# Moving 96 modulation tiles into the pauses between projections, and the tails' transpositions out of them

## The chip, the cores and the metric

One core of a Trainium2 chip runs the whole step. The metric is the device time in microseconds, the median of several executions.

## The reference, cut to what matters

Four layers, each a token mixer and a feed-forward mixer, on 576 tokens (512 of a prompt, 64 of eight sampled sequences). Every sub-layer is wrapped in two norms and is modulated by shift, scale and gate, which come from a product of the conditions of nine sequences with `ada_w` (1024 x 6144 in each layer).

```python
mods = einsum('bd,lde->lbe', silu(c), ada_w) + ada_b[:, None]      # per layer, 6 parts of 1024
for i in range(4):
    sh1, sc1, g1, sh2, sc2, g2 = split(mods[i], 6)
    u = rmsnorm(x, norm_g[i, 0]) * (1 + sc1) + sh1
    o = mixer[i % 3](u)             # short conv, stick-breaking attention, RWKV-7, short conv
    x = x + g1 * rmsnorm(o, norm_g[i, 1])
    u = rmsnorm(x, norm_g[i, 2]) * (1 + sc2) + sh2
    gate, up = split(u @ f_w_gu[i], 2)                             # 1024 -> 2 x 2816
    gate_c, ffn_rows = causal_dwconv(gate, state_ffn_conv[i], f_conv[i])
    o = (silu(gate_c) * up) @ f_w_down[i]
    x = x + g2 * rmsnorm(o, norm_g[i, 3])
# the last two rows of each convolution's input are outputs too (conv_a_*, ffn_conv_*)
```

## The kernel before

Activations lie as features x tokens. Every weight tile (128 outputs, 512 KB) is read into one of four `raw` buffers in the order of a list (`ring`), split by ScalarE and VectorE into a high and a low part (`SH`, `SL`), and multiplied in three passes, 48 matmuls a tile. The tiles of `ada_w` go through the same four buffers and are multiplied as they are (`modulation`, 8 records); 8 of them make one of the three parts of a half (a half is one sub-layer), and in the list they stand behind the weight tiles of a projection, about one behind each. After each `out` and `down` projection there is a pause: root and reciprocal of the sums of squares, `spread_roots`, the post norm and residual on VectorE, squares of the new `X` on ScalarE with their sums on TensorE, a second root, and the pre norm, behind which the next stage's `first_pair` begins. In the pause TensorE also transposes the convolution's last rows (`TL`, to be written out) and the next convolution's taps and state rows (`srow`), each batch copied out by ScalarE through the one bank `TR`.

Of the kernel before, what the change touches and what calls it, by code (L numbers as in the profile page):

```python
# [5 lines left out]
F32 = mybir.dt.float32  # L6
# [4 lines left out]
P = 128  # L11
# [3 lines left out]
KT = D // P  # L15
# [7 lines left out]
F = 2816  # L23
# [76 lines left out]
def trunk_program(nc, x, o, depth=DEPTH):  # L100

    ctx = ExitStack()
    with ctx:
# [32 lines left out]
        yrow = sb("yrow", [P, 5, D], F32, h_at)  # L136
        rout = sb("rout", [HIST * NSEQ, F], F32, h_at)
        srow = sb("srow", [3 + NB * HIST, F], F32, h_end - 4 * F)
# [290 lines left out]
        class Stage:  # L429
# [4 lines left out]
            def __init__(s, name, layer, n, body, src, per_tile=1, groups=(), tiles=None):  # L434
                s.name, s.layer, s.n, s.body, s.src, s.per_tile, s.groups = name, layer, n, body, src, per_tile, groups
                s.tiles = tiles or n * body // per_tile

            def after(s, c):

                first = {0: 0, 1: 0, 2: 2}.get(c, c + 1)  # L440
                return s.ada[first:first + (0, 2, 2)[c] if c < 3 else first + 1]

            def ended(s, c):

                return [a // KT for a in s.after(c) if a % KT == KT - 1] if c >= 0 else []

# [33 lines left out]
        ring, slot_of = [], []  # L480
        for s in plan:
            s.ada = list(range(KT * len(GROUPS), KT * (len(GROUPS) + len(s.groups))))
            GROUPS += s.groups
            s.m0, s.t0, s.n0, s.cv0, s.mix0 = m, t, len(ring), cv, mix
            for c in range(s.n * s.body):
                slot_of.append(len(ring))
                ring.append((s, c, None))
                ring += [(s, c, a) for a in s.after(c)]
            m += s.n * s.body
            t += s.tiles  # L490
            cv += {"in": KT, "gu": FT}.get(s.name, 0)
            mix += {"in": KT, "gu": FT, "qkv": KT, "g2": KT}.get(s.name, 0)
            s.m1, s.t1, s.cv1, s.mix1 = m, t, cv, mix
# [28 lines left out]

        block = ctx.enter_context(nc.Block())
# [28 lines left out]
        def _(pe):  # L554
# [557 lines left out]
            for s in plan:  # L1112
# [23 lines left out]
                if s.name in ("out", "down"):  # L1136
# [3 lines left out]


                    for c in range(tiles * s.n):
                        tile(s, c, None, hi, lo, parts,
                             lambda k: pe.wait_ge(mix_ready, s.mix0 - (FT if s.name == "down" else KT) + k + 1) if c == 0 else None,
                             lambda q: modulations(s, s.per_tile * c + q))
                        if c:
                            sum_squares(c - 1)
                    sum_squares(KT - 1)
                    spread_roots()
                    turns_left = []  # L1150
                    if s.name == "out":
                        if s.layer % 3 == 0:
                            pe.wait_ge(tail_ready, s.cv0)
                            for g in range(2):
                                turns_left.append(([TL[:, 4 * g + q, :] for q in range(4)], P, HIST * NSEQ, P))
                        pe.wait_ge(rows_in, 32 * (s.layer + 1))
                        turns_left.append(([srow[:, g * P:(g + 1) * P] for g in range(FT)], 3 + NB * HIST, P, 3 + NB * HIST))
                    else:
                        pe.wait_ge(tail_ready, s.cv0)
                        for g in range(0, FT, 4):  # L1160
                            turns_left.append(([TL[:, q, :] for q in range(g, min(g + 4, FT))], P, HIST * NSEQ, P))
                    nxt = plan[plan.index(s) + 1] if s.m1 < SLOTS else None
                    if nxt is None:
                        for srcs, r, c, w in turns_left:
                            transposes(srcs, r, c, w)
                        pe.wait_ge(x_ready, NU * 2 * depth)
# [5 lines left out]
                    else:  # L1172
                        for srcs, r, c, w in turns_left[:3]:
                            transposes(srcs, r, c, w)
                        for k in range(KT):
                            sum_squares(k)
                            for srcs, r, c, w in turns_left[3 + k:4 + k]:
                                transposes(srcs, r, c, w)
                        spread_roots()


        @block.scalar
        def _(act):
# [45 lines left out]

            def squares(between):  # L1230


                for step in between[:3]:
                    step()
                for k in range(KT):
                    act.wait_ge(x_ready, NU * count["x"] + unit_of[k] + 1)
                    square(X[:, k, :])
                    for step in between[3 + k:4 + k]:
                        step()
                count["x"] += 1  # L1240
                root()
# [82 lines left out]
            def project(s):  # L1324
                count["xf"] = 0
                act.wait_ge(sq_used, count["sq"])
                act.wait_ge(rows_out, 16 * count["rows"])
                for g in range(2):
# [147 lines left out]
            for s in plan:  # L1476
                if s.name in ("in", "gu"):
                    act.wait_ge(sq_used, count["sq"])
                    if due(16 * count["rows"]):
                        act.wait_ge(rows_out, 16 * count["rows"])  # L1480
                if s.name == "in":
# [34 lines left out]
                if s.name == "qkv":  # L1516
                    act.wait_ge(rows_out, 16 * count["rows"])
                    for c in range(s.n * s.body):
# [11 lines left out]
                if s.name in ("out", "down"):  # L1530
                    act.wait_ge(tail_ready, s.cv0)
                    act.preload_act_table_set("sqrt_and_others")
                    for c in range(s.n * s.body):
                        ahead(s, c, None)
                        if c % s.per_tile == s.per_tile - 1:
# [3 lines left out]
                            square(tile_ps(t))  # L1539
                            copy(halves_of(O[:, e, :]), tile_ps(t)).then_inc(tile_free[t.mod(2)], 1)  # L1540
                    root()
                    bank = ps[0:HIST * NSEQ, TR, :]
                    between = []
                    if s.name == "out":
                        if s.layer % 3 == 0:
                            for g in range(2):
                                between.append(lambda g=g: turned(rout[:, 512 * g:512 * (g + 1)], bank))
                            count["rows"] += 2
                        between.append(lambda: turned(ST[:], ps[:, TR, 0:FT * (3 + NB * HIST)].rearrange("p (g c) -> p g c", g=FT)))
                    else:  # L1550
                        for g in range(0, FT, 4):
                            w = min(4, FT - g) * P
                            between.append(lambda g=g, w=w: turned(rout[:, g * P:g * P + w], bank[:, 0:w]))
                        count["rows"] += 2
                    if s.m1 < SLOTS:
                        nxt = plan[plan.index(s) + 1]
                        squares(between)
                        act.wait_ge(mod_ready, GROUPS.index((count["half"], 0)) + 1)
                        pre_norm(nxt.name != "rwkv")
                    else:  # L1560
                        for step in between:
                            step()
                        act.wait_ge(rows_out, 16 * count["rows"])
                        for g in range(5):
# [6 lines left out]
        def _(dve):  # L1571
            count = dict(seq=0, ss=0, u=0, group=0, tiles=0, x=0)

# [80 lines left out]
            def pre_norm(half, split=True):  # L1654
# [3 lines left out]
                if due(count["x"]):  # L1658
                    dve.wait_ge(x_ready, NU * count["x"])
                us, uh, ul = deep(samples(Uf)), samples(Uh).bitcast(F32), samples(Ul)  # L1660

# [371 lines left out]
            for s in plan:  # L2033
# [63 lines left out]
                if s.name in ("out", "down"):  # L2097
                    half = 2 * s.layer + (s.name == "down")
                    for c in range(s.n * s.body):
                        ahead(s, c, None)  # L2100
# [7 lines left out]
                    if s.name == "out":  # L2108
                        if s.layer % 3 == 2:
                            dve.wait_ge(x_back, 16)  # L2110
                        post_norm()
                        pre_norm(2 * s.layer + 1)
                    else:
                        post_norm()
                        if s.m1 < SLOTS:
                            pre_norm(2 * s.layer + 2, plan[plan.index(s) + 1].name != "rwkv")


        @block.gpsimd
        def _(pool):  # L2120
# [216 lines left out]
            for s in plan:  # L2337
# [28 lines left out]
                if s.name == "out":  # L2366
                    l = s.layer
                    pool.wait_ge(main_used, s.m1)
                    pool.dma_start(srow[0:3, :], x["f_conv"][l]).then_inc(rows_in, 16)
# [45 lines left out]
```

## Time and profile before

| | before |
|---|---|
| median of 3 runs | 3985.12 us (3981.05 to 3988.99) |
| profiled execution: its time, its span | 3974.76 us, 3973.1 us |
| TensorE busy | 3574.2 us (90%) |
| VectorE, ScalarE, GpSimd busy | 1576.0, 1300.0, 411.3 us |
| granted TensorE clock, mean of the span | 0.922 |
| read from HBM | 333.44 MB |
| chain that ended last | PE 82%, DVE 8%, issue 3%, ACT 3% |

Rows below give a start or a busy time in us of the span; "x" counts instructions. The chain is followed back from the last instruction: at each step to what released it.

### The profile page before, as it was taken

What the parts mean: (1) busy time and instruction counts of PE and PEld (TensorE: products, weight loads), DVE (VectorE), ACT (ScalarE), POOL (GpSimd) and SP (SyncE); (2) the same over time, 40 slices, a digit from 0 to 9 for tenths busy, and PEclk for the clock granted to TensorE, in tenths of its full rate; (3) what the DMA queues carried; (4) which work ended last, traced back from release to release, by engine and by line L of the source; (5) the groups of instructions that cost most, each with busy time, mean ns of one, the idle gap of its engine ahead of it and who ended that gap; (6) DMA issues with size and microseconds to landing.
All of it is one profiled execution on the core that took longest, in us unless ns stands there. A gap on an engine that the chain in (4) does not pass through costs nothing.

```text
span 3973.1 us, 76835 instructions
## 1 busy us (share of the span) xinstructions
PE 3574.2 (90%) x33232; PEld 3233.9 (81%) x33232; DVE 1576.0 (40%) x2263; ACT 1300.0 (33%) x2088; POOL 411.3 (10%) x862
## 2 busy tenths in 40 slices
PE   5998999989788789999688789988999989989997
PEld 3997999879336679999477678867999969989996
DVE  1435442231451244432434654454443244354422
ACT  2224442222442234432333322323443222244422
POOL 1000000000452100000000432300000000000000
PEclk9998999989897589999689789988999989989998
DMA  4542224535102212235234100011223535312221
GB/s 161 153 145 69 83 81 125 149 98 154 54 0 91 85 56 79 84 103 153 69 103 115 50 16 15 20 41 56 80 84 99 152 97 147 111 54 84 78 83 46
DMA packets 450251, 350.04 MB, mean 88 GB/s; under 512 B 14652, under 2 KB 417100, under 8 KB 449596
## 3 DMA queue, kind: packets, MB, share of 16 engines
q1 hardware_dynamic: 439776, 308.58, 26.7%
q0 software_dynamic: 9616, 35.34, 2.9%
q8 instruction: 208, 3.41, 0.4%
q10 hardware_dynamic: 608, 2.36, 0.2%
q14 instruction: 43, 0.35, 0.0%
HBM read 333.44 MB, written 12.79 MB: 87 GB/s over the span
## 4 chain that ended last, share of the span: by engine, by line
PE 82%; DVE 8%; issue 3%; ACT 3%; POOL 2%; DMA 2%; POOLq 0%; ACTq 0%; SPq 0%; DVEq 0%
PE ps L572 57%; PE ps L870 6%; PE ps L796 3%; PE ps L638 2%; PE ps L797 2%; PE ps L798 2%; PE ps L667 1%; PE ps L757 1%; PE ps L583 1%; PE ps L719 1%; DVE XMf L1829 1%; PE ps L595 1%; DVE XMl L1833 1%; PE ps L749 1%; ACT SQ L1208 1%
## 5 line engine op out<-in xcount | busy, mean ns | idle before, releaser
L1583 DVE TENSOR_TENSOR SL<-raw,SH 128x1024 fp32r<-128x1024 f32 x408 | 500.2, 1226 | 1611.0 <-ACT SH L1185 1611.0
L1185 ACT ACTIVATE SH<-raw 128x1024 fp32r<-128x1024 f32 x408 | 432.2, 1060 | 1673.2 <-PE ps L572 1287.1
L572 PE MATMUL ps<-Uh,SH 128*128 128x288 f32 x3744 | 808.6, 298 | 3.4 <-DVE GP L2060 1.5
L572 PE MATMUL ps<-Uh,SL 128*128 128x288 f32 x3744 | 801.3, 296 | 0.0
L572 PE MATMUL ps<-Ul,SH 128*128 128x288 f32 x3744 | 801.0, 296 | 0.0
L572 PEld LDWEIGHTS ps<-Uh,SH 128*128 128x128 f32 x3744 | 601.6, 189 | 31.6 <-issue 26.8
L572 PEld LDWEIGHTS ps<-Ul,SH 128*128 128x128 f32 x3744 | 603.0, 189 | 0.0
L572 PEld LDWEIGHTS ps<-Uh,SL 128*128 128x128 f32 x3744 | 603.0, 189 | 0.0
L572 PE MATMUL ps<-Hh,SH 128*128 128x288 f32 x1792 | 394.1, 302 | 5.7 <-DVE SL L1583 3.3
L572 PE MATMUL ps<-Hh,SL 128*128 128x288 f32 x1792 | 384.4, 296 | 0.0
L572 PE MATMUL ps<-Hl,SH 128*128 128x288 f32 x1792 | 384.0, 296 | 0.0
L572 PEld LDWEIGHTS ps<-Hh,SH 128*128 128x128 f32 x1792 | 287.5, 189 | 35.1 <-issue 35.1
L572 PEld LDWEIGHTS ps<-Hl,SH 128*128 128x128 f32 x1792 | 289.3, 189 | 0.0
L572 PEld LDWEIGHTS ps<-Hh,SL 128*128 128x128 f32 x1792 | 289.2, 189 | 0.0
L2152 POOL COPY TL<-GP 128x2 f32 (+1 forms) x104 | 45.6, 438 | 1437.9 <-ACT GP L1185 1067.0
L796 PE MATMUL ps<-XMh,SH 128*128 128x288 f32 x448 | 142.4, 318 | 39.6 <-DVE XMl L1833 39.4
L1733 DVE SCALAR_TENSOR_TENSOR CV<-GP,ST,CV 128x592 f32<-128x592 f32 x176 | 147.0, 835 | 25.6 <-DVE CV L1733 0.6
L797 PE MATMUL ps<-XMl,SH 128*128 128x288 f32 x448 | 137.1, 306 | 0.0
L798 PE MATMUL ps<-XMh,SL 128*128 128x288 f32 x448 | 136.3, 304 | 0.0
L796 PEld LDWEIGHTS ps<-XMh,SH 128*128 128x128 f32 x448 | 88.8, 198 | 54.3 <-issue 44.5
L1185 ACT ACTIVATE Hh<-Hf (+1 forms) x112 | 76.0, 684 | 170.5 <-DVE Hf L2093 108.3
L796 PE MATMUL ps<-Uh,SH 128*128 128x288 f32 x224 | 74.6, 333 | 49.9 <-DVE Ul L1672 25.9
(407 smaller groups left out, 4902.5 us busy)
## 6 DMA issues: line engine op xcount, KB each, us to landing
raw<-in_ada_w SPq DMA_DIRECT2D x176, 512.0 KB, 4.1
raw<-in_f_w_gu SPq DMA_DIRECT2D x176, 512.0 KB, 3.7
raw<-in_f_w_down SPq DMA_DIRECT2D x64, 448.0 KB, 4.9
raw<-in_a_w_in SPq DMA_DIRECT2D x48, 512.0 KB, 5.2
raw<-in_f_w_down SPq DMA_DIRECT2D x32, 512.0 KB, 5.2
raw<-in_b_w_qkv SPq DMA_DIRECT2D x24, 512.0 KB, 5.3
raw<-in_r_w_rkv SPq DMA_DIRECT2D x24, 512.0 KB, 5.3
PRE<-in_ada_w SPq DMA_DIRECT2D x4, 2048.0 KB, 25.2
```

Of the source, the lines that this page charges most:

```text
L572: mm = pe.matmul(ps[:, b + h, 0:TH], w, a[:, k, h * TH:(h + 1) * TH], start=on, stop=off)
L583: mm = pe.matmul(ps[32 * g:32 * g + 32, SS, 0:TQ], ones[:], SQ[:, n % 2, g * TQ:(g + 1) * TQ], start=(k == 0), stop=(k == KT - 1), skip_gr ...
L595: pe.matmul(ps[:, RB, g * TQ:g * TQ + w], pick(g), RC[:, 0:w], start=True, stop=True, skip_group_check=True)
L638: mm = pe.matmul(ps[32 * g:32 * g + 32, ADA, 0:2 * P], CT[:, k, :], src[:, 2 * P * g:2 * P * g + 2 * P], start=(k == 0), stop=(k == KT - 1 ...
L796: pe.matmul(out, wh, hi[:, cols], start=start, stop=False)
L797: pe.matmul(out, wh, lo[:, cols], start=False, stop=False)
L798: return pe.matmul(out, wl, hi[:, cols], start=False, stop=stop)
L870: mm = lambda out, l, r, start=False: pe.matmul(out, l, r, start=start, stop=True, skip_group_check=True)
L1185: copy = lambda out, in_: act.activation(out, in_, ACT.Copy)
L1583: dve.tensor_tensor(SL[:, m.mod(2)], raw[:, n.mod(4)], SH[:, m.mod(2)].bitcast(F32), ALU.subtract)\
L1733: ins = dve.scalar_tensor_tensor(CV[:, 0:CW], src, w(tap), CV[:, 0:CW], ALU.mult, ALU.add)
L2152: pool.tensor_copy(tl[:, 0:HIST], GP[:, g, NP_TOK:NP_TOK + HIST])
```

## The change

For six stages (`qkv` of layer 1, `rwkv` of layer 2, `in` of layer 3, and `down` of layers 0 to 2), the first 16 of their 24 `ada_w` tiles leave the projection. They stand in the list of reads behind the first two weight tiles of the stage that follows a pause, and are multiplied in that pause: three ahead of the first `spread_roots`, one behind each of the eight sums of squares, five behind the second `spread_roots`. For `down` it is the pause ahead of its `gu`. The eight that remain follow the weight tiles one by one from the third on. The transpositions of `TL` and `srow` are made between the tiles of the `out` or `down` projection before the pause; `srow` is loaded from that projection's first tile on, and `rout` lies in other memory.

```diff
         par = sb("par", [P, D], F32, h_at)
         xrow = sb("xrow", [P, 5, D], F32, h_at + 4 * D)
         yrow = sb("yrow", [P, 5, D], F32, h_at)
-        rout = sb("rout", [HIST * NSEQ, F], F32, h_at)
+        rout = sb("rout", [HIST * NSEQ, F], F32, u_at + KT * ROW)
         srow = sb("srow", [3 + NB * HIST, F], F32, h_end - 4 * F)
         PRE = sb("PRE", [P, 2 * KT, D], F32, h_at + 24 * D)
         raw = sb("raw", [P, 4, KT, P])
...
             def __init__(s, name, layer, n, body, src, per_tile=1, groups=(), tiles=None):
                 s.name, s.layer, s.n, s.body, s.src, s.per_tile, s.groups = name, layer, n, body, src, per_tile, groups
                 s.tiles = tiles or n * body // per_tile
+                s.ada, s.gap, s.lead, s.early = [], [], [], False
 
             def after(s, c):
 
+                if s.early:
+                    return s.ada[c - 2:c - 1] if c > 1 else []
                 first = {0: 0, 1: 0, 2: 2}.get(c, c + 1)
                 return s.ada[first:first + (0, 2, 2)[c] if c < 3 else first + 1]
 
             def ended(s, c):
 
-                return [a // KT for a in s.after(c) if a % KT == KT - 1] if c >= 0 else []
+                return [a // KT for a in s.after(c) if a % KT == KT - 1] if c >= 0 else s.lead if c == -1 else []
 
         def stages_of(l):
             kind, j = l % 3, l // 3
...
         m = t = cv = mix = 0
         GROUPS = [(0, 0), (0, 1)]
         ring, slot_of = [], []
-        for s in plan:
+        for q, s in enumerate(plan):
             s.ada = list(range(KT * len(GROUPS), KT * (len(GROUPS) + len(s.groups))))
             GROUPS += s.groups
-            s.m0, s.t0, s.n0, s.cv0, s.mix0 = m, t, len(ring), cv, mix
+            if q and len(s.groups) == 3:
+                before = plan[q - 1] if s.name == "down" else s
+                before.gap, s.ada, s.early = s.ada[:2 * KT], s.ada[2 * KT:], True
+                s.lead = [before.gap[-1] // KT]
+        for s in plan:
+            s.m0, s.t0, s.n0, s.cv0, s.mix0 = m, t, len(ring) + len(s.gap), cv, mix
+            assert len(s.gap) % 4 == 0
             for c in range(s.n * s.body):
+                if c == 2:
+                    ring += [(s, 1, a) for a in s.gap]
                 slot_of.append(len(ring))
                 ring.append((s, c, None))
                 ring += [(s, c, a) for a in s.after(c)]
...
                     c += 1
 
 
+
+        def tails(s):
+
+
+            if s.name == "down":
+                return {g // 4: [("tail", g, min(g + 4, FT))] for g in range(0, FT, 4)}
+            groups = {4: [("rows", 0, FT)]}
+            if s.layer % 3 == 0:
+                groups.update({g: [("tail", 4 * g, 4 * g + 4)] for g in range(2)})
+            return groups
 
         block = ctx.enter_context(nc.Block())
 
...
                     tiles = s.body // s.per_tile
 
 
+                    groups = tails(s)
                     for c in range(tiles * s.n):
                         tile(s, c, None, hi, lo, parts,
                              lambda k: pe.wait_ge(mix_ready, s.mix0 - (FT if s.name == "down" else KT) + k + 1) if c == 0 else None,
                              lambda q: modulations(s, s.per_tile * c + q))
                         if c:
                             sum_squares(c - 1)
+                        for kind, g0, g1 in groups.get(c, ()):
+                            if kind == "tail":
+                                pe.wait_ge(tail_ready, s.cv0)
+                                transposes([TL[:, q, :] for q in range(g0, g1)], P, HIST * NSEQ, P)
+                            else:
+                                pe.wait_ge(rows_in, 32 * (s.layer + 1))
+                                transposes([srow[:, g * P:(g + 1) * P] for g in range(FT)], 3 + NB * HIST, P, 3 + NB * HIST)
                     sum_squares(KT - 1)
+                    nxt = plan[plan.index(s) + 1] if s.m1 < SLOTS else None
+                    gap = nxt.gap if nxt else []
+                    for a in gap[:3]:
+                        modulation(a)
                     spread_roots()
-                    turns_left = []
-                    if s.name == "out":
-                        if s.layer % 3 == 0:
-                            pe.wait_ge(tail_ready, s.cv0)
-                            for g in range(2):
-                                turns_left.append(([TL[:, 4 * g + q, :] for q in range(4)], P, HIST * NSEQ, P))
-                        pe.wait_ge(rows_in, 32 * (s.layer + 1))
-                        turns_left.append(([srow[:, g * P:(g + 1) * P] for g in range(FT)], 3 + NB * HIST, P, 3 + NB * HIST))
-                    else:
-                        pe.wait_ge(tail_ready, s.cv0)
-                        for g in range(0, FT, 4):
-                            turns_left.append(([TL[:, q, :] for q in range(g, min(g + 4, FT))], P, HIST * NSEQ, P))
-                    nxt = plan[plan.index(s) + 1] if s.m1 < SLOTS else None
                     if nxt is None:
-                        for srcs, r, c, w in turns_left:
-                            transposes(srcs, r, c, w)
                         pe.wait_ge(x_ready, NU * 2 * depth)
                         for g in range(4):
                             for hh in range(2):
...
                         for hh in range(2):
                             transposes([X[:, 4 * hh + q, NP_TOK:T] for q in range(4)], P, NS_TOK, P)
                     else:
-                        for srcs, r, c, w in turns_left[:3]:
-                            transposes(srcs, r, c, w)
                         for k in range(KT):
                             sum_squares(k)
-                            for srcs, r, c, w in turns_left[3 + k:4 + k]:
-                                transposes(srcs, r, c, w)
+                            for a in gap[3 + k:4 + k]:
+                                modulation(a)
                         spread_roots()
+                        if gap:
+                            turn(gap[0] // KT)
+                        for a in gap[3 + KT:]:
+                            modulation(a)
 
 
         @block.scalar
...
                     act.wait_ge(ada_turned, group)
                 copy(MR[:], ps[:, ADA, 0:2 * P]).then_inc(mr_ready, 1)
 
-            def squares(between):
-
-
-                for step in between[:3]:
-                    step()
+            def squares(gap):
+
+
                 for k in range(KT):
                     act.wait_ge(x_ready, NU * count["x"] + unit_of[k] + 1)
                     square(X[:, k, :])
-                    for step in between[3 + k:4 + k]:
-                        step()
+                    if gap and k == 5:
+                        take_rows(gap[0] // KT)
                 count["x"] += 1
                 root()
 
...
             def project(s):
                 count["xf"] = 0
                 act.wait_ge(sq_used, count["sq"])
-                act.wait_ge(rows_out, 16 * count["rows"])
                 for g in range(2):
                     turned(SHR[:, 512 * g:512 * (g + 1)], ps[0:NSEQ, TR, :])
                 for path, c, j, mu, t in lanes():
...
             for s in plan:
                 if s.name in ("in", "gu"):
                     act.wait_ge(sq_used, count["sq"])
-                    if due(16 * count["rows"]):
-                        act.wait_ge(rows_out, 16 * count["rows"])
                 if s.name == "in":
                     def step(c, i, s=s):
                         ahead(s, c, i)
...
                             copy(Hh[:, bass.ds(f, 1), :], Hf[:, bass.ds(f, 1), :]).then_inc(hh_ready, 1)
                     run(act, s, step)
                 if s.name == "qkv":
-                    act.wait_ge(rows_out, 16 * count["rows"])
                     for c in range(s.n * s.body):
                         ahead(s, c, None)
                         t = At(s.t0 + c)
...
                 if s.name in ("out", "down"):
                     act.wait_ge(tail_ready, s.cv0)
                     act.preload_act_table_set("sqrt_and_others")
+                    groups = tails(s)
+                    if due(16 * count["rows"]):
+                        act.wait_ge(rows_out, 16 * count["rows"])
+                    count["rows"] += 2 * (s.name == "down" or s.layer % 3 == 0)
                     for c in range(s.n * s.body):
                         ahead(s, c, None)
                         if c % s.per_tile == s.per_tile - 1:
...
                             act.wait_ge(main_used, s.m0 + c + 1)
                             square(tile_ps(t))
                             copy(halves_of(O[:, e, :]), tile_ps(t)).then_inc(tile_free[t.mod(2)], 1)
+                            for kind, g0, g1 in groups.get(e, ()):
+                                if kind == "tail":
+                                    turned(rout[:, g0 * P:g1 * P], ps[0:HIST * NSEQ, TR, 0:(g1 - g0) * P])
+                                else:
+                                    turned(ST[:], ps[:, TR, 0:FT * (3 + NB * HIST)].rearrange("p (g c) -> p g c", g=FT))
                     root()
-                    bank = ps[0:HIST * NSEQ, TR, :]
-                    between = []
-                    if s.name == "out":
-                        if s.layer % 3 == 0:
-                            for g in range(2):
-                                between.append(lambda g=g: turned(rout[:, 512 * g:512 * (g + 1)], bank))
-                            count["rows"] += 2
-                        between.append(lambda: turned(ST[:], ps[:, TR, 0:FT * (3 + NB * HIST)].rearrange("p (g c) -> p g c", g=FT)))
-                    else:
-                        for g in range(0, FT, 4):
-                            w = min(4, FT - g) * P
-                            between.append(lambda g=g, w=w: turned(rout[:, g * P:g * P + w], bank[:, 0:w]))
-                        count["rows"] += 2
                     if s.m1 < SLOTS:
                         nxt = plan[plan.index(s) + 1]
-                        squares(between)
+                        squares(nxt.gap)
                         act.wait_ge(mod_ready, GROUPS.index((count["half"], 0)) + 1)
                         pre_norm(nxt.name != "rwkv")
                     else:
-                        for step in between:
-                            step()
-                        act.wait_ge(rows_out, 16 * count["rows"])
                         for g in range(5):
                             r = P if g < 4 else NS_TOK
                             for hh in range(2):
...
 
         @block.vector
         def _(dve):
-            count = dict(seq=0, ss=0, u=0, group=0, tiles=0, x=0)
+            count = dict(seq=0, ss=0, u=0, group=0, x=0, rows=0)
 
             def link(ins):
 
...
                     rms()
                 if due(count["x"]):
                     dve.wait_ge(x_ready, NU * count["x"])
+                if due(16 * count["rows"]):
+                    dve.wait_ge(rows_out, 16 * count["rows"])
                 us, uh, ul = deep(samples(Uf)), samples(Uh).bitcast(F32), samples(Ul)
 
                 def scaled(k):
...
                     run(dve, s, step)
                 if s.name in ("out", "down"):
                     half = 2 * s.layer + (s.name == "down")
+                    nxt = plan[plan.index(s) + 1] if s.m1 < SLOTS else None
+                    count["rows"] += 2 * (s.name == "down" or s.layer % 3 == 0)
                     for c in range(s.n * s.body):
                         ahead(s, c, None)
                         if c % s.per_tile == s.per_tile - 1:
...
                     if s.name == "out":
                         if s.layer % 3 == 2:
                             dve.wait_ge(x_back, 16)
-                        post_norm()
-                        pre_norm(2 * s.layer + 1)
-                    else:
-                        post_norm()
-                        if s.m1 < SLOTS:
-                            pre_norm(2 * s.layer + 2, plan[plan.index(s) + 1].name != "rwkv")
+                    post_norm()
+                    if nxt:
+                        pre_norm(half + 1, nxt.name != "rwkv")
+                        if nxt.gap:
+                            take_mods(nxt.gap[0] // KT)
 
 
         @block.gpsimd
...
                     run(pool, s, step, 2)
                 if s.name == "out":
                     l = s.layer
-                    pool.wait_ge(main_used, s.m1)
+                    pool.wait_ge(main_used, s.m0 + 1)
                     pool.dma_start(srow[0:3, :], x["f_conv"][l]).then_inc(rows_in, 16)
                     pool.dma_start(srow[3:, :], x["state_ffn_conv"][l].rearrange("b r f -> (b r) f")).then_inc(rows_in, 16)
                     if l % 3 == 0:
```

## Rows read from the trace of the kernel before

**Rows 1.** Chain of work in order of time: start us, us, what.

```profile
108.19 6.57 PE ps L572 x48
115.34 6.57 PE ps L572 x48
...
354.43 281.02 PE ps L572 x2106
```

**Rows 2.** Timeline of the pause after the first down projection.

```profile
795.48 0.68 ACT L1208 ACTIVATE SQ<-X 128x576 f32<-128x576 f32 x1 [0.35 <-DVE X L1640]
...
799.21 0.71 PE L583 MATMUL ps<-SQ,ones 128*32 128x144 f32 x8 [1.25 <-ACT SQ L1208]
...
808.31 0.38 ACT L1214 ACTIVATE RC<-ps,epsc 128x144 f32<-128x144 f32 x1 [0.83 <-PE ps L583]
...
816.70 0.58 PE L796 MATMUL ps<-Uh,SH 128*128 128x288 f32 x1 [4.32 <-DVE Ul L1672]
```

**Rows 3.** Line 638, modulations at the start: ns min/median/max, first and last start.

```profile
L638 PE MATMUL ps<-PRE,CT x128: 379/379/636, 52.3 to 60.6; 128*32 128x256 f32 x128
```

## The prediction

> Where the change takes work away, TensorE bounds the kernel. In a projection, 2,106 matmuls take 281.02 us, 0.133 us each, so a bare tile of 48 is worth 6.40 us; a tile with one modulation behind it starts 7.15 us after the one before [rows 1]. A modulation therefore costs about 0.75 us there. Six groups of 16, 96 of 176, leave the projections: 72 us. I count 68, since the RWKV stage also waits for others and gives less.
>
> Against that, the tails' and state rows' transpositions now stand in projections. A batch of four took about 1 us at the pause's lower clock; estimated at 0.5 to 0.8 us at full clock, some 32 batches cost 20 us.
>
> In a pause the chain is VectorE, ScalarE and the sums of squares. After the first down projection the squares ran from 795.48 to 808.31 us, because six transpositions were copied out between them, and the first matmul of the next pair came at 816.70 [rows 2]. The 16 modulations are not free there: at the start 16 of them took 8.3 us [rows 3]; eight sit between sums of squares of 0.71 us [rows 2], and only four weight buffers feed them, so late tiles wait for their transfer. I expect the squares to take about 10 us: 2 to 3 us less than before after a down, 2 to 3 us more after an out. The first pair should then find a higher clock and run about 3 us faster. Together the pauses give back about 10 us. Sum: 68 less 20 plus 10, about 58 us.
>
> The strongest way to the other side: the transfers through four buffers and the half clock put each of the 16 modulations on the chain, every pause grows by some 12 us, and six pauses cost 72 us against 48 us net gained, about 4010 us.
>
> I predict 3927 us, range 3900 to 3960; faster by over 0.2% 0.91, within 0.2% 0.04, slower by over 0.2% 0.05.

## The result, and the profile after

The changed kernel took 3926.52 us (median of 4 runs, 3923.55 to 3934.86), the kernel before 3985.51 us in the 4 runs beside them: a ratio of 0.9851, interval 0.9829 to 0.9873, or 59 us.

| | after |
|---|---|
| profiled execution: its time, its span | 3924.92 us, 3923.2 us |
| TensorE busy | 3539.9 us (90%) |
| VectorE, ScalarE, GpSimd busy | 1576.9, 1298.6, 410.5 us |
| granted TensorE clock, mean of the span | 0.932 |
| read from HBM | 333.44 MB |
| chain that ended last | PE 83%, DVE 8%, issue 3%; POOL, ACT and DMA 2% each |

The two profiled spans differ by 49.9 us, less than the medians. Rows of the chain of work after, in order of time (start us, us, what), which answer to [rows 1]:

```profile
109.72 6.57 PE ps L593 x48
116.86 6.57 PE ps L593 x48
...
360.31 275.42 PE ps L593 x2064
...
891.54 83.18 PE ps L593 x624
```

The first two rows are tiles of the first `in`, which the change leaves as it was; they still start 7.14 us apart, with a modulation between them. The third row, a `gu` stage without modulations, takes 0.133 us a matmul as before. New is the last row: 13 tiles of the `qkv` projection run without a break, 83.18 / 13 = 6.40 us each, where there was a modulation behind every one.

Rows of the timeline in the pause after the first down projection, which answer to [rows 2], with the modulations (line 659) and what they waited for:

```profile
791.43 1.26 ACT L1228 ACTIVATE SQ<-X 128x576 f32<-128x576 f32 x2 [7.72 <-DVE X L1647]
792.25 0.71 PE L604 MATMUL ps<-SQ,ones 128*32 128x144 f32 x8 [5.84 <-ACT SQ L1228]
...
797.30 0.64 PE L659 MATMUL ps<-raw,CT 128*32 128x256 f32 x8 [0.17 <-DMA raw<-in_ada_w]
...
800.22 0.64 PE L659 MATMUL ps<-raw,CT 128*32 128x256 f32 x8 [2.04 <-DMA raw<-in_ada_w]
...
801.50 0.64 PE L659 MATMUL ps<-raw,CT 128*32 128x256 f32 x8 [0.39 <-DMA raw<-in_ada_w]
...
802.45 0.38 ACT L1234 ACTIVATE RC<-ps,epsc 128x144 f32<-128x144 f32 x1 [2.92 <-PE ps L604]
...
808.79 0.74 DVE L1681 SCALAR_TENSOR_TENSOR Ul<-Uf,MOD,Uh 128x512 fp32r<-128x512 f32 x1
...
812.24 0.64 PE L659 MATMUL ps<-raw,CT 128*32 128x256 f32 x8 [2.79 <-DMA raw<-in_ada_w]
...
812.81 0.59 PE L817 MATMUL ps<-Uh,SH 128*128 128x288 f32 x1
```

From the first square to the second root are 11.0 us instead of 12.8. But the modulations now wait for their tiles, and the last one, at 812.24, stands right ahead of the first matmul of the pair (the first two weight tiles of the next stage, multiplied together). The operand that this matmul waited for before, the first `Ul`, is done at 809.53 (808.79 + 0.74), 3.3 us ahead of it.

Rows that answer to [rows 3], modulations at the start (ns min/median/max, first and last start), show the same median as before; the row of 16 takes 9.1 us instead of 8.3, with a break of 0.9 us between its two groups of eight:

```profile
L659 PE MATMUL ps<-PRE,CT x128: 379/379/636, 52.5 to 61.6; 128*32 128x256 f32 x128
```

Where the time went, stage by stage, in us. Each stretch is worked out from the trace, from the end of the last matmul of one stage to the first of the next, so all stretches add up to the span; those left out of the table differ by less than 2 us from column to column. The last three columns are the first three experiments below. A pause ends with the first matmul of the pair; a pair ends where the third tile starts, so before, it holds two modulations where the stage is `qkv` or `in`.

| stretch | before | after | transpositions alone | modulations alone | no transfers |
|---|---|---|---|---|---|
| downs of layers 0, 1, 2 | 161.3, 161.5, 161.2 | 151.9, 151.9, 151.9 | 163.6, 162.7, 163.2 | 150.1, 150.0, 150.1 | 151.9, 151.9, 151.9 |
| down of layer 3 | 144.3 | 146.2 | 146.2 | 144.3 | 146.2 |
| `qkv`, second `in` | 158.0, 159.3 | 147.2, 147.2 | 157.8, 158.6 | 147.2, 147.2 | 147.2, 147.2 |
| RWKV projections | 283.4 | 264.0 | 283.6 | 264.0 | 263.3 |
| four outs, sum | 226.8 | 232.7 | 234.3 | 225.7 | 233.6 |
| pauses after out 0, 1, 2 | 28.5, 27.6, 26.5 | 33.5, 32.9, 32.1 | 27.0, 26.5, 27.6 | 32.9, 31.6, 32.3 | 26.5, 25.9, 25.7 |
| pauses after down 0, 1, 2 | 32.1, 46.8, 33.5 | 31.8, 48.7, 32.9 | 28.1, 41.4, 28.0 | 37.0, 53.7, 36.3 | 26.3, 39.8, 26.4 |
| pause after out 3 | 28.0 | 27.4 | 26.4 | 26.4 | 27.6 |
| pairs after out 0, 1, 2 | 16.7, 17.0, 16.8 | 13.9, 15.3, 14.3 | 17.0, 16.8, 17.3 | 14.7, 14.7, 14.9 | 16.7, 16.7, 16.6 |
| pairs after down 0, 2 | 18.6, 18.1 | 14.8, 15.6 | 17.9, 18.4 | 15.3, 15.5 | 16.9, 17.0 |
| attention | 381.6 | 391.4 | 398.3 | 395.7 | 387.2 |
| from the last down to the end | 45.0 | 43.3 | 43.3 | 44.7 | 43.3 |
| span | 3973.1 | 3923.2 | 3986.1 | 3925.7 | 3884.4 |

### The profile page after: what moved, and what is told of

Same layout as the page of the kernel before. It is cut to its first block, busy times and chain, and to the rows that moved or that the text cites. A ratio compares the mean times of both kernels' runs of the same rounds, so it can differ in the third digit from the quotient of the medians.

```text
span 3923.2 us, 76827 instructions
## 1 busy us (share of the span) xinstructions
PE 3539.9 (90%) x33232; PEld 3231.5 (82%) x33232; DVE 1576.9 (40%) x2263; ACT 1298.6 (33%) x2088; POOL 410.5 (10%) x862
## 3 DMA queue, kind: packets, MB, share of 16 engines
HBM read 333.44 MB, written 12.79 MB: 88 GB/s over the span
## 4 chain that ended last, share of the span: by engine, by line
PE 83%; DVE 8%; issue 3%; POOL 2%; ACT 2%; DMA 2%; POOLq 0%; DVEq 0%; ACTq 0%
PE ps L593 58%; PE ps L891 6%; PE ps L817 3%; PE ps L818 2%; PE ps L819 2%; PE ps L659 2%; DMA raw<-in_ada_w 1%; PE ps L688 1%; PE ps L740 1%; PE ps L778 1%; DVE XMf L1838 1%; PE ps L604 1%; DVE XMl L1842 1%; PE ps L770 1%; PE ps L723 1%
## 5 line engine op out<-in xcount | busy, mean ns | idle before, releaser
L593 PE MATMUL ps<-Uh,SH 128*128 128x288 f32 x3744 | 806.1, 297 | 1.5 <-DVE GP L2069 1.1
L593 PEld LDWEIGHTS ps<-Uh,SH 128*128 128x128 f32 x3744 | 602.4, 189 | 18.4 <-issue 16.9
L817 PE MATMUL ps<-XMh,SH 128*128 128x288 f32 x448 | 141.5, 316 | 36.8 <-DVE XMl L1842 36.8
L659 PE MATMUL ps<-raw,CT 128*32 128x256 f32 x1408 | 120.3, 428 | 42.6 <-DMA raw<-in_ada_w 42.4
L817 PEld LDWEIGHTS ps<-XMh,SH 128*128 128x128 f32 x448 | 89.0, 199 | 45.8 <-issue 36.3
```

The costliest lines, as they stand in the source:

```text
L593: mm = pe.matmul(ps[:, b + h, 0:TH], w, a[:, k, h * TH:(h + 1) * TH], start=on, stop=off)
L659: mm = pe.matmul(ps[32 * g:32 * g + 32, ADA, 0:2 * P], CT[:, k, :], src[:, 2 * P * g:2 * P * g + 2 * P], start=(k == 0), stop=(k == KT - 1 ...
L817: pe.matmul(out, wh, hi[:, cols], start=start, stop=False)
```

## The experiments

**Transpositions alone.** The changed kernel, in which no stage gives its modulations to a pause.

```diff
-            if q and len(s.groups) == 3:
+            if False:
```

> The transpositions and the load of the state rows stand where the change put them, but no modulation tile goes into a pause. If the 96 modulations that leave the projections are the gain, almost nothing is left here: the projections grow by about 14 us (the last down projection, which has no modulations, went from 144.30 to 146.23 us, the four out projections by 0.1 to 2.2 us), the three pauses behind a down that is followed by a layer shrink by about 6 us each because the squares no longer wait for copies of rows, the end by 2 us: about 3979 us, 3970 to 3990. If the relief of the pauses is what pays, this alone brings half of the gain or more: 3955 us or less.

Measured: 3983.43 us against 3982.59 us of the kernel before, ratio 1.0, interval 0.9986 to 1.0013. The wait lists of TensorE in the pause after the first down (what waited, for what: us in total, times, longest us), before and here:

```profile
PE ps L583 <- ACT SQ L1208: 7.1, 7, 1.8
PE ps L796 <- DVE Ul L1672: 4.3, 1, 4.3
PE ps L595 <- DVE RC L1600: 3.9, 2, 2.3
PE ps L667 <- ACT rout L1185: 1.4, 2, 0.7
```

```profile
PE ps L604 <- ACT SQ L1228: 8.7, 5, 5.8
PE ps L817 <- DVE Ul L1681: 4.3, 1, 4.3
PE ps L616 <- DVE RC L1607: 3.9, 2, 2.3
```

The wait for the copy of rows is gone, and from the first square to the second root are 7.7 us instead of 12.8. The pauses after downs shrink by 4.0 to 5.5 us (about 6 were expected); of the others three shrink by 1.1 to 1.6 us and one grows by 1.1. The projections pay it back: the four downs grow by about 7 us together and the outs by 7.5. In this half of the change lies none of the gain.

**Modulations alone.** The kernel before, with the list of reads and the modulations of the changed one; the transpositions stay in the pauses.

```diff
...
+                before = plan[q - 1] if s.name == "down" else s
+                before.gap, s.ada, s.early = s.ada[:2 * KT], s.ada[2 * KT:], True
...
+                    for a in gap[:3]:
+                        modulation(a)
                     spread_roots()
                     turns_left = []
...
                                 transposes(srcs, r, c, w)
+                            for a in gap[3 + k:4 + k]:
+                                modulation(a)
                         spread_roots()
+                        if gap:
+                            turn(gap[0] // KT)
+                        for a in gap[3 + KT:]:
+                            modulation(a)
...
```

> The 96 modulations go into the pauses as in the change, the transpositions stay in the pauses as before. If the modulations are the gain and the transpositions hide behind the waits for ada_w tiles, the projections give 70 us and are spared the 14 us of transpositions, and the pauses behind a down grow by a few us against the change: 3915 to 3935 us. If the transpositions had to leave so that the modulations fit, each of the six pauses grows by 5 us or more against the change: 3945 us or more.

Measured: 3922.73 us against 3982.59 us before; ratio 0.9832 with an interval of 0.9799 to 0.9864 (the two medians alone divide to 0.985), which overlaps that of the whole change. The modulations alone carry the gain. The projections are shorter than in the changed kernel (150.0 against 151.9 us a down), the pauses after downs 3.4 to 5.3 us longer, so the transpositions do not hide there; the two cancel. The pauses after outs differ little (1.3 us shorter to 0.2 us longer).

**Pauses without transfers.** The changed kernel, but the modulations of the pauses multiply the tile that the next stage's third product holds ready, and 96 tiles of `ada_w` are not read.

```diff
-            s.m0, s.t0, s.n0, s.cv0, s.mix0 = m, t, len(ring) + len(s.gap), cv, mix
+            s.m0, s.t0, s.n0, s.cv0, s.mix0 = m, t, len(ring), cv, mix
...
-                if c == 2:
-                    ring += [(s, 1, a) for a in s.gap]
...
-            def modulation(a):
+            def modulation(a, held=None):
...
-                    n = ada_slot[a]
+                    n = ada_slot[a] if held is None else slot_of[held.m0 + 2]
...
```

> The changed kernel, but the modulations of the pauses multiply a weight tile that already lies in a buffer (the third tile of the next stage), and their 96 tiles of ada_w are not read: that part of the modulations is left out. If the pauses are as long as they are because TensorE waits for tiles through four buffers, each of the six pauses shrinks by 5 to 6 us (TensorE waited 8 to 11 us in each, part of it beside the pre norm): 3885 to 3900 us. If the modulations' own time at the lower clock, or the chain of VectorE and ScalarE, sets the pause, it hardly moves: 3915 us or more.

Measured: 3894.22 us against 3982.59 us before; ratio 0.9786, interval 0.9758 to 0.9814. TensorE's waits in the pause after the first down, in the changed kernel and here:

```profile
PE ps L604 <- ACT SQ L1228: 7.2, 2, 5.8
PE ps L659 <- DMA raw<-in_ada_w: 7.0, 7, 2.8
PE ps L616 <- DVE RC L1607: 1.0, 2, 0.6
```

```profile
PE ps L602 <- ACT SQ L1226: 7.2, 2, 5.8
PE ps L815 <- DVE Ul L1679: 1.8, 1, 1.8
PE ps L614 <- DVE RC L1605: 1.6, 2, 1.2
PE ps L657 <- ACT MR L1203: 0.3, 1, 0.3
```

All six pauses shrink, by 5.4 to 8.9 us, 41 us together; the five pairs give 10 us of it back. The modulations' own time costs nothing there: with 16 of them and no transfer the pause after the first down is 26.3 us, without any modulation (transpositions alone) 28.1 us, and the other five pauses are shorter with them as well, by 0.5 to 1.8 us.

**The two kernels once more**, unchanged, one execution each, for the attention stage.

> The kernel before once more, for a second profile of its attention stage, whose program the change leaves as it was and which took 381.62 us in the first profile, 391.41 in the changed kernel's and 398.28, 395.73 and 387.18 us in those of the three experiments. If its length is a matter of the clock that each execution happens to be granted, this one differs from 381.62 us by several us. If the change itself lengthens the stage, it is 380 to 383 us again.

> The changed kernel once more, for the same question: by chance of the clock its attention stage differs from 391.41 us by several us, anywhere from 381 to 399; if the change lengthens it, it is 390 to 393 us again. Its pauses and projections should come back within 1 or 2 us.

Measured: 3977.95 us and 3914.78 us. Rows of the attention stage (stretch and its length; busy time of TensorE, its weight loads, VectorE, ScalarE and GpSimd, each with the count of instructions; granted clock, share of the DMA engines, GB/s): the kernel before and before again, after and after again:

```profile
993.25:1374.87 381.62, 301.73 (x1531) 187.01 (x1529) 124.91 (x227) 130.93 (x259) 132.98 (x280) 0.79 0.18 59
```

```profile
994.03:1379.19 385.16, 305.33 (x1531) 188.54 (x1529) 124.78 (x227) 130.85 (x259) 132.56 (x280) 0.78 0.17 58
```

```profile
974.73:1366.13 391.40, 315.77 (x1528) 191.34 (x1529) 125.16 (x225) 131.14 (x259) 132.36 (x280) 0.76 0.17 57
```

```profile
974.52:1361.35 386.83, 306.46 (x1528) 186.46 (x1529) 124.45 (x225) 130.98 (x259) 132.38 (x280) 0.78 0.17 58
```

The same kernel differs by 3.5 and by 4.6 us from one profile to the next, with the granted clock, so a part of the 9.8 us need be no effect of the change. Whether all of it is chance, two profiles each do not settle: the two of the kernel before are the shortest of all seven. The spans of this pair differ by 62.6 us, those of the first by 49.9. The projections came back within half a microsecond, but for the second `in` before (0.8 us); the pauses with modulations within 1.8 us, the pairs behind them within 2.3 us.

## Why the prediction was right

**The main cause.** The gain is the 96 modulations that left the projections, where TensorE works without a pause, for the pauses behind `out` and `down`, in which it has little to do (in the six pauses that took them it stood idle for 12.9 to 27.9 us each before). In the projections each had cost 0.7 to 1.2 us, 76 us together. With them moved alone and the transpositions left in place, the kernel took 3922.73 us against 3982.59 us before; with the transpositions moved alone it took 3983.43 us. The whole change took 3926.52 us against a forecast of 3927, in a range of 3900 to 3960. The main term was right in kind and close in size; that the total came within 1 us is luck, since three misses cancelled, as the sum below shows.

**The cost of a modulation in a projection: right.** It was taken as the distance of two tiles with a modulation between them (7.15 us) less a bare tile (6.40 us), 0.75 us, not as the 0.52 us that one takes at the start, where 16 stand in a row. The three downs lost 11.1 to 11.5 us for 16 modulations in the run without the moved transpositions, 0.7 us each. `qkv` lost 10.8 us for 14 and the second `in` 12.1, about 0.8 us each, and what is left of them is mostly tiles in one stretch. Here a short operation between long products cost more than itself.

**The RWKV stage: undersized.** It was to give less than the others, because TensorE waits there for other engines. Its projections went from 283.4 to 264.0 us, 1.2 us for each of 16 modulations and the most of all stages. Rows of these projections, before and after (stretch and its length; busy time of TensorE, its weight loads, VectorE, ScalarE and GpSimd; granted clock, DMA share, GB/s):

```profile
1954.15:2237.57 283.42, 238.75 (x1638) 219.18 (x1638) 105.74 (x131) 94.67 (x127) 17.80 (x40) 0.87 0.33 95
1941.36:2205.38 264.02, 226.76 (x1508) 215.87 (x1508) 105.52 (x130) 94.29 (x126) 17.72 (x40) 0.87 0.25 71
```

TensorE's busy time fell by 12.0 us, the 0.75 us of each modulation, and its idle time by 7.4 us more: one wait for the low part of a weight tile (`SL`) went from 7.1 to 2.7 us, the waits for the mixed inputs (`XMl`) from 39.4 to 36.8 us together. That the weights come sooner because fewer `ada_w` tiles share their four buffers there fits, but was not tested. All modulations together gave 76 us in the projections, not 68: three downs 34, `qkv` and `in` 23, RWKV 19.

**The transpositions in the projections: right in kind, oversized.** The transpositions that moved in among the tiles of `out` and `down` were put at 20 us, 0.5 to 0.8 us for each of 32 batches. The downs pay 1.9 us each for six batches (the last down, which has no modulations, went from 144.3 to 146.2 us), the outs 5.9 us together: 13 us, about 0.3 us a batch in a down.

**The pauses: the step that failed.** They were to give back about 10 us together. The sums of squares were to take about 10 us in each, 2 to 3 us less than before after a down and 2 to 3 us more after an out, which cancels, and the first two tiles of the next stage (the pair) were to run 3 us faster. From the first square to the second root it took 11.0 to 12.6 us after a down (12.8 before) and 11.6 to 12.7 us after an out (6.9 to 7.7 before). The six pauses grew by 16.9 us together and the five pairs behind them gave 13.4 us back: 3.5 us lost in place of 10 us gained. The end of the kernel gave 1.7 us. What was undersized is the wait for tiles. TensorE waited 5.8 to 10 us for `ada_w` in each of these pauses, 42 us in all. When its modulations multiplied a tile that was there already, the squares took 8.1 to 8.7 us, the six pauses shrank by 41 us, and the kernel took 3894.22 us. A reading was off too: the 12.8 us before were put down to six transpositions copied out between the squares. In the trace three of the copies (791.14, 792.84 and 794.54) start ahead of the first square at 795.48 and three (798.00, 800.91 and 803.39) between them.

How the wait comes about shows in the windows of the pause after the first down (columns as above), changed kernel:

```profile
786.00:790.00 4.00, 0.41 (x5) 0.27 (x3) 3.52 (x5) 0.00 (x0) 0.00 (x0) 0.87 0.99 382
791.00:794.00 3.00, 1.75 (x24) 1.32 (x28) 3.00 (x4) 1.56 (x3) 0.00 (x0) 0.50 0.03 10
797.00:803.00 6.00, 3.01 (x59) 1.41 (x56) 0.33 (x2) 2.17 (x5) 0.00 (x0) 1.00 0.95 342
799.00:803.00 4.00, 2.00 (x36) 0.99 (x40) 0.14 (x1) 0.91 (x2) 0.00 (x0) 1.00 1.01 393
803.00:806.00 3.00, 2.44 (x28) 1.54 (x20) 1.48 (x3) 0.00 (x0) 0.00 (x0) 1.00 0.95 320
```

The three modulations ahead of the first `spread_roots` free three buffers, and the transfers fill them again by about 791. Then they stand still (a share of 0.03 from 791 to 794): all four buffers are full, VectorE (the third busy time) makes the post norm, and nothing frees a buffer before the modulation behind the first sum of squares. From 797 on, the transfers are what is busy: a share of 0.95 at 342 GB/s, and 393 GB/s from 799 to 803. A tile of 512 KB then takes 1.3 to 1.5 us, over twice the 0.64 us that the modulation needs. The Trainium skill ("DMA: Bandwidth & Descriptors", Specifications) puts the limit of HBM for one core at about 358 GB/s. The 393 GB/s of this trace lie above that figure, so it did not bound this stretch.

**The pair behind the pause: right size, half of the reason.** It was to find a higher clock and run 3 us faster. The five pairs ran 1.8 to 3.8 us faster; behind a down, about 1.5 us of that (an estimate: two modulations of 0.75 us) are modulations that used to stand in the pair. Rows of the pair after the first out, before, after, and with the modulations on a tile that was there already:

```profile
337.73:354.33 16.60, 15.07 (x96) 14.52 (x96) 10.31 (x16) 7.34 (x11) 0.48 (x2) 0.83 0.00 1
346.46:360.21 13.75, 13.35 (x100) 12.88 (x96) 8.94 (x15) 6.62 (x10) 0.47 (x2) 1.00 0.49 121
337.82:354.44 16.62, 14.66 (x96) 14.23 (x96) 10.46 (x17) 7.34 (x11) 0.48 (x2) 0.90 0.00 1
```

At a granted clock of 1.00 instead of 0.83, TensorE's own work is 1.7 us shorter (13.35 us against 15.07), as forecast; the other 1.1 us are idle time. The clock did not do it alone: without the transfers it was 0.90, and the pair took 16.6 us, as before. TensorE stood idle there for 2.0 us, for VectorE's pre norm (the second wait below lies ahead of the pair's first matmul):

```profile
PE ps L815 <- DVE Ul L1677: 2.0, 1, 2.0
PE ps L815 <- DVE Ul L1679: 1.8, 1, 1.8
```

In the changed kernel the same list holds 0.4 us. The pair waits less because it starts later: the late tiles hold it back until more of its operands are done. So a part of the pair's gain is the pause's loss coming back: without the transfers the six pauses were 41 us shorter, and the five pairs 10 us longer.

**The way to the other side: named rightly, too strong.** The strongest counter-case was that the transfers through four buffers and the half clock put each modulation on the chain and every pause grows by some 12 us. That the transfers put modulations on the chain came true. It cost about 7 us a pause (41 us in six), and the pauses grew by 5.6 us at most against before, not by 12, because without the transfers they would have become shorter.

**The sum.** 76 us from the modulations, less 13.4 for the transpositions, less 3.5 in the pauses and pairs, 1.7 gained at the end and 1.5 lost at the start and in the first `in`: 59.5 us. The forecast had 58, and the medians differ by 59.0. Three misses cancelled: 8 us too little from the modulations, some 7 too much for the transpositions, some 13 too much from the pauses. Attention, which no term named, took 9.8 us more in the first profile of the changed kernel, which accounts for the 50 us between the spans of that pair of profiles. With both kernels profiled once more the difference was 1.7 us there, and 62.6 us in the spans. Whether the change lengthens attention by a few us stays open.

## What to carry to other kernels

Price an interruption of a dense stretch by the distance of the long products around it, with it and without it, and not by its own busy time. Work that is moved into a pause of an engine may be free for that engine and still be paid for in transfers: look at how many buffers it has, when the first of them is freed, and whether the transfers stand still just before they are wanted. When two halves of a change go together, run each alone: here one half was the whole gain, and the other gave in the pauses what it took in the projections.

## What the runs showed of the hardware that was not expected

Modulations filled the pause after the first down at no cost of their own: 26.3 us with 16 that read a tile at hand, 28.1 us with none, the transpositions being out of the pause in both. The granted clock of these two pauses, in the rows of the windows (columns as above), first with the 16, then with none:

```profile
775.28:801.61 26.33, 15.36 (x232) 9.94 (x231) 18.73 (x26) 10.38 (x17) 0.00 (x0) 0.87 0.07 22
```

```profile
789.49:817.61 28.12, 11.20 (x103) 6.72 (x101) 19.20 (x28) 9.88 (x16) 0.00 (x0) 0.57 0.09 25
```

The clock is a mean of two levels, 1.2 and 2.4 GHz. With the modulations between, TensorE's small steps ran more often at the higher: a sum of squares of eight matmuls took 0.43 us at the higher and 0.71 us at the lower.

The attention stage, whose program is the same in every kernel here, took from 381.6 to 398.3 us in seven profiles, with a granted clock of 0.79 in the shortest and 0.75 in the longest. Two profiles of one kernel differed by up to 4.6 us there; the rest of the 16.7 us lies between kernels, and what sets the clock there was not tested. So stages were compared here, and not spans.
